# Feed-forward's first product from feature-major to token-major tiles in an encoder trunk

## What was changed

The first product becomes token-major too. The activations `gx` are held as 128x128 tiles, and 512 columns of the first weights stream, repacked on the host in groups of 512 columns. A group of four units gives 256 tokens by 512 hidden features in two banks. ScalarE rectifies them with the token's inverse root as its scale, and squares; VectorE turns the result by blocks of 32x32 into `turned`; ScalarE and VectorE split the turned tiles into `mid`, high and low, in the first two units of the next group. The last column group of `x` at each stage end, which TensorE turned, is turned by VectorE's blocks as well, and the inverse roots are spread over partitions for the mixers alone. In the stages ahead, the turning of a group starts a unit earlier, in the group's own last unit. The inner loop over units is unrolled.

```diff
         out_banks = ((ps_v[:], acc[0][:]), (scores_flat[0], scores_flat[1])) * 2
         ffn_banks = ((scores_flat[0], scores_flat[1]), (ps_v[:], acc[1][:])) * 2
-        chunk_banks = ffn_banks[:COL_GROUPS - 1] + ((ps_v[:], ps_aux[:]),)
-        turn_banks = (attn_flat, ps_o[:])
-        spread_bank = {N_MIX0: ps_aux[:], N_FFN0: ps_aux[:], N_MIX1: scores_flat[0], N_FFN1: ps_aux[:]}
+        up_banks = ((acc[0][:], attn_flat), (ps_o[:], ps_aux[:])) * 2
+        spread_bank = (ps_aux[:], scores_flat[0])
 
...
-            def norm_end(n, group):
-
-                squares(n, group, COL_GROUPS - 1)()
-                turned_hi(n, COL_GROUPS - 1)()
-
-            def hidden(u, w, m, f, k, o=0, ow=0, om=0, of=0):
-                def hi_hidden():
-                    act.wait_ge(squared, k + 1 + om)
-                    act.activation(mid[:, f + of, 0:SEQ], square[:], ACT.Copy).then_inc(mid_hi, 1)
-                narrow(u, w, o, ow, second=[hi_hidden])
-
-            def group(u, G, g, m, w, o=0, oG=0, om=0):
+            def rectify(J, u, oJ, o):
+
+                def step():
+                    act.wait_ge(inv_ready, (N_FFN0, N_FFN1)[J >= UP_GROUPS] + 1)
+                    act.wait_ge(hidden_turned, QUADS * J + QUADS * oJ)
+                    for t in range(QT):
+                        if t == 0:
+                            act.wait_ge(up_first_done, J + 1 + oJ)
+                        else:
+                            act.wait_ge(w_used, 2 * u + 2 - N0 + 2 * o)
+                        act.activation(hidden_tok[:, t, :], up_banks[J % COL_GROUPS][t], ACT.Relu,
+                                       scale=rstd_col[:, t:t + 1]).then_inc(rectified, 1)
+                    for t in range(QT):
+                        act.wait_ge(rectified, QT * J + t + 1 + QT * oJ)
+                        act.activation(hidden_tok[:, t, :], hidden_tok[:, t, :], ACT.Square).then_inc(squared, 1)
+                return step
+
+            def hi_hidden(J, g, oJ):
+
+                def step():
+                    act.wait_ge(hidden_turned, QUADS * (J + 1) + QUADS * oJ)
+                    for j in range(0, TILES, 2):
+                        f = TILES * g + j
+                        act.activation(mid[:, f:f + 2, 0:SEQ], turned[:, j:j + 2, :], ACT.Copy).then_inc(mid_hi, 2)
+                return step
+
+            def up_group(J, u, g, m, n, o=0, oJ=0, om=0):
+
+                start = [squares(n, groups_before(n) - 1, COL_GROUPS - 1)] if n is not None else []
+                before = [turned_hi(n, COL_GROUPS - 1)] if n is not None else []
+                if g:
+                    before = [hi_hidden(J - 1, g - 1, oJ)]
+                quarter(u, o, first=start)
+                quarter(u + 1, o, first=before)
+                quarter(u + 2, o)
+                quarter(u + 3, o, first=[rectify(J, u + 3, oJ, o)])
+
+            def down_group(u, G, g, J, m, o=0, oG=0, om=0):
                 for q in range(4):
-                    quarter(u + q, o)
-
-            norm_end(N_FFN0, G_OUT0 + COL_GROUPS - 1)
-            feed_forward(act, 0, hidden, group)
-            wide_stage(U_QKV1 - KT, G_OUT1 - COL_GROUPS, N_MIX1, (none, none, none, none))
-            norm_end(N_MIX1, G_OUT1 - 1)
+                    quarter(u + q, o, first=[hi_hidden(J, COL_GROUPS - 1, oG)] if (g, q) == (0, 1) else [])
+
+            def last_hidden(J):
+                return (none, dict(first=[hi_hidden(J, COL_GROUPS - 1, 0)]), none, none)
+
+            feed_forward(act, 0, up_group, down_group)
+            wide_stage(U_QKV1 - KT, G_OUT1 - COL_GROUPS, N_MIX1, last_hidden(UP_GROUPS - 1))
 
             def o_squares(h):
...
-                        u = u0 + 4 * g + q
+                        u, group = u0 + 4 * g + q, g0 + g
                         if g == 0 and q < 3:
                             quarter(u, **last[q])
                         elif q == 3:
-                            quarter(u, first=[add_group(u, g0 + g, g, banks)])
-                        elif q < 2:
-                            quarter(u, first=[turn_blocks(n, g0 + g - 1, g - 1, 2 * q)],
-                                    second=[turn_blocks(n, g0 + g - 1, g - 1, 2 * q + 1)])
+                            quarter(u, first=[add_group(u, group, g, banks), turn_x(n, group, g, 0)],
+                                    second=[turn_x(n, group, g, 1)])
+                        elif q == 0:
+                            quarter(u, first=[turn_x(n, group - 1, g - 1, 2)], second=[turn_x(n, group - 1, g - 1, 3)])
+                        elif q == 1:
+                            quarter(u, first=[turned_lo(n, g - 1)])
                         else:
-                            quarter(u, second=[turned_lo(n, g - 1)])
+                            quarter(u)
 
             def norm_end(n):
 
-                token_stats(n)()
-                turned_lo(n, COL_GROUPS - 1)()
+                group, g = groups_before(n) - 1, COL_GROUPS - 1
+                return (dict(first=[token_stats(n), turn_x(n, group, g, 2)], second=[turn_x(n, group, g, 3)]),
+                        dict(first=[turned_lo(n, g)]))
 
             none = dict()
             wide_stage(U_OUT0, G_OUT0, N_FFN0, out_banks,
                        (dict(first=[lo_attn(A_HEADS - 1)], second=[lo_mix(GROUPS - 1)]),
                         dict(first=[lo_att0(A_HEADS - 1)]), none))
-            norm_end(N_FFN0)
...
-            def hidden(u, w, m, f, k, o=0, ow=0, om=0, of=0):
-
-                def evac():
-                    sum_product(w, ow)
-                    dve.scalar_tensor_tensor(relu[:], summed, 0.0, rstd[:], ALU.max, ALU.mult).then_inc(scaled, 1)
-                    dve.wait_ge(scaled, w + 1 + ow)
-                    dve.wait_ge(mid_ready, m + om)
-                    dve.tensor_tensor(square[:], relu[:], relu[:], ALU.mult).then_inc(squared, 1)
-
-                def lo_hidden():
-                    dve.wait_ge(mid_hi, m + 1 + om)
-                    dve.tensor_tensor(mid[:, f + of, SEQ:], square[:], mid[:, f + of, 0:SEQ].bitcast(F32),
-                                      ALU.subtract).then_inc(mid_ready, 1)
-
-                n = {U_FF0: N_FFN0, U_FF1: N_FFN1}.get(u) if isinstance(o, int) else None
-                narrow(u, w, evac, o, first=[] if n is None else [token_rstd(n)], second=[lo_hidden])
-
-            def group(u, G, g, m, w, o=0, oG=0, om=0):
-                for q in range(4):
-                    quarter(u + q, o, first=[add_group(u + 3, G, g, chunk_banks, o, oG)] if q == 3 else [])
+
+            def turn_hidden(J, m, i, oJ=0, om=0):
+
+                def step():
+                    dve.wait_ge(squared, QT * (J + 1) + QT * oJ)
+                    if J % UP_GROUPS:
+                        dve.wait_ge(mid_ready, m + om)
+                    else:
+                        dve.wait_ge(gx_ready, KT * ((N_FFN0, N_FFN1)[J // UP_GROUPS] + 1))
+                    for j in range(QUADS):
+                        ins = dve.transpose(turned_blocks[j * QUAD:(j + 1) * QUAD, :, :, i, :],
+                                            hidden_blocks[i * QUAD:(i + 1) * QUAD, :, :, j, :])
+                    ins.then_inc(hidden_turned, 1)
+                return step
+
+            def lo_hidden(g, m, om=0):
+
+                def step():
+                    for j in range(0, TILES, 2):
+                        f = TILES * g + j
+                        dve.wait_ge(mid_hi, m + j + 2 + om)
+                        dve.tensor_tensor(mid[:, f:f + 2, SEQ:], turned[:, j:j + 2, :],
+                                          mid[:, f:f + 2, 0:SEQ].bitcast(F32), ALU.subtract).then_inc(mid_ready, 2)
+                return step
+
+            def hidden_end(J, g, m, oJ=0, om=0):
+
+                return (dict(first=[turn_hidden(J, m, 2, oJ, om)], second=[turn_hidden(J, m, 3, oJ, om)]),
+                        dict(first=[lo_hidden(g, m, om)]))
+
+            def up_group(J, u, g, m, n, o=0, oJ=0, om=0):
+
+                end = (none, none)
+                if g:
+                    end = hidden_end(J - 1, g - 1, m - TILES, oJ, om)
+                elif n is not None:
+                    end = norm_end(n)
+                quarter(u, o, **end[0])
+                quarter(u + 1, o, **end[1])
+                quarter(u + 2, o)
+                quarter(u + 3, o, first=[turn_hidden(J, m, 0, oJ, om)], second=[turn_hidden(J, m, 1, oJ, om)])
+
+            def down_group(u, G, g, J, m, o=0, oG=0, om=0):
+
+                end = hidden_end(J, COL_GROUPS - 1, m, oG, om) if g == 0 else (none, none)
+                quarter(u, o, **end[0])
+                quarter(u + 1, o, **end[1])
+                quarter(u + 2, o)
+                quarter(u + 3, o, first=[add_group(u + 3, G, g, ffn_banks, o, oG)])
 
             dve.wait_ge(qk_ready, 2 * A_HEADS)
-            feed_forward(dve, 0, hidden, group)
-            wide_stage(U_QKV1 - KT, G_OUT1 - COL_GROUPS, N_MIX1, ffn_banks, (none, none, none))
-            norm_end(N_MIX1)
```

(188 more changed lines are left out.)

39 lines of the change are left out of this document (16 added, 23 removed).

## The program it belongs to

```python
def sqrelu_mlp(h, w1, w2):                      # w1 2048 x 8192, w2 8192 x 2048
    return jnp.square(jax.nn.relu(h @ w1)) @ w2

for i in range(DEPTH):
    h = rmsnorm(x, norm_mix_g[i])
    x = x + mixer(h)                            # even_mixer or diff_attention
    x = x + sqrelu_mlp(rmsnorm(x, norm_ffn_g[i]), w_ff1[i], w_ff2[i])
return rmsnorm(x, norm_final_g)
```

## The kernel as it stood

| | before |
|---|---|
| median of three runs | 2156.89 us |
| profiled execution, its own time | 2157.42 us |
| span of its profile | 2155.6 us |
| TensorE busy, matmul / weight load | 2145.7 us (100%) / 1829.0 us (85%) |
| VectorE busy / ScalarE busy | 1454.7 us (67%) / 1022.2 us (47%) |
| granted TensorE clock over the span | 0.999 |
| chain that ended last, TensorE's share | 96% |
| moved by DMA | 408.92 MB, 190 GB/s in the mean |

### Its profile

One profiled execution on the slowest core, in us unless ns is written; L12 is line 12 of the kernel. 1 busy time (PEld: TensorE's weight loads), 2 busy tenths in 40 slices (PEclk: granted clock), 3 DMA queues, 4 the chain that ended last, 5 costly groups with the idle time before them and its releaser, 6 DMA issues.

```text
span 2155.6 us, 30911 instructions
## 1 busy us (share of the span) xinstructions
PE 2145.7 (100%) x11086; PEld 1829.0 (85%) x11086; DVE 1454.7 (67%) x2095; ACT 1022.2 (47%) x1430; POOL 15.1 (1%) x28
## 2 busy tenths in 40 slices
PE   9999999999999999999999999999999999999998
PEld 8888888888888888888888888888888888888887
DVE  7777778755754665677777777787646656755754
ACT  6445445544543443444545545555434434534543
POOL 1000000000000000000000000000000000000000
PEclk9999999999999999999999999999999999999999
DMA  9654456555555555555544544555555555555553
GB/s 330 233 175 158 162 190 216 193 195 189 184 194 194 194 187 190 189 195 194 179 175 174 176 167 165 195 187 186 194 196 189 187 192 193 191 194 183 191 195 117
DMA packets 63569, 408.92 MB, mean 190 GB/s; under 512 B 6678, under 2 KB 12566, under 8 KB 15483
## 3 DMA queue, kind: packets, MB, share of 16 engines
q1 hardware_dynamic: 60304, 402.42, 52.1%
q10 hardware_dynamic: 2730, 3.55, 0.5%
q0 software_dynamic: 448, 1.77, 0.2%
HBM read 405.58 MB, written 2.14 MB: 189 GB/s over the span
## 4 chain that ended last, share of the span: by engine, by line
PE 96%; DVE 2%; issue 1%; ACT 1%; POOL 0%; POOLq 0%; DVEq 0%; ACTq 0%
PE acc L1127 32%; PE acc L1131 16%; PE ps_scores L1159 6%; PE ps_scores L1160 6%; PE ps_scores L1161 6%; PE ps_v L1159 4%; PE ps_v L1160 4%; PE ps_v L1161 4%; PE acc L1159 2%; PE acc L1160 2%; PE acc L1161 2%; PE ps_aux L1159 2%; PE ps_aux L1160 2%; PE ps_aux L1161 2%; PE ps_scores L1216 1%; PE ps_o L1216 1%
## 5 line engine op out<-in xcount | busy, mean ns | idle before, releaser
L682 DVE TENSOR_TENSOR w_lo<-raw,w_hi 128x1024 fp32r<-128x1024 f32 x744 | 908.6, 1223 | 445.6 <-ACT w_hi L373 441.8
L373 ACT ACTIVATE w_hi<-raw 128x1024 fp32r<-128x1024 f32 x744 | 787.2, 1059 | 610.9 <-PE ps_scores L1161 241.6
L1127 PE MATMUL acc<-gx,w_hi 128*128 128x512 f32 x3008 | 947.6, 396 | 0.0
L1131 PEld LDWEIGHTS acc<-gx,w_lo 128*128 128x128 f32 x3008 | 565.0, 188 | 133.4
L1131 PE MATMUL acc<-gx,w_lo 128*128 128x256 f32 x3008 | 591.5, 278 | 0.0
L1127 PEld LDWEIGHTS acc<-gx,w_hi 128*128 128x128 f32 x3008 | 460.2, 189 | 3.1 <-issue 1.2
L1159 PE MATMUL ps_scores<-w_hi,mid 128*128 128x512 f32 x640 | 249.0, 389 | 0.0
L1160 PE MATMUL ps_scores<-w_lo,mid 128*128 128x512 f32 x640 | 249.0, 389 | 0.0
L1161 PE MATMUL ps_scores<-w_hi,mid 128*128 128x512 f32 x640 | 249.0, 389 | 0.0
L380 ACT ACTIVATE copied<-acc 128x256 f32<-128x256 f32 x188 | 72.0, 383 | 318.3 <-PE acc L1131 318.3
L715 DVE TENSOR_TENSOR head<-acc,copied 128x256 f32<-128x256 f32 x188 | 79.9, 425 | 177.4 <-ACT copied L380 175.1
(11 more groups left out here) (204 smaller groups left out, 1672.8 us busy)
## 6 DMA issues: line engine op xcount, KB each, us to landing
raw<-weights_dram SPq DMA_DIRECT2D x372, 1024.0 KB, 4.8
raw<-opening_dram SPq DMA_DIRECT2D x5, 512.0 KB, 8.4
bias<-bias_line SPq DMA_DIRECT2D x2, 1024.0 KB, 10.5
x<-x_tok_dram SPq DMA_DIRECT2D x2, 1024.0 KB, 11.9
bias<-bias_line ACTq DMA_DIRECT2D x2, 1024.0 KB, 10.7
raw<-opening_dram SPq DMA_DIRECT2D x5, 256.0 KB, 5.6
bias<-x_fm_dram SPq DMA_DIRECT2D x5, 256.0 KB, 8.5
bias<-bias_line SPq DMA_DIRECT2D x2, 512.0 KB, 13.1
```

What stands on the lines that cost most here:

```text
L373: act.activation(w_hi[:, n % RING, :], raw[:, u % RAW_SLOTS, part * HALF:(part + 1) * HALF], ACT.Copy).then_inc(hi_ready, 1)
L682: dve.tensor_tensor(w_lo[:, n % RING, :], raw[:, u % RAW_SLOTS, part * HALF:(part + 1) * HALF], w_hi[:, n % RING, :].bitcast(F32), ALU.sub ...
L1127: pe.matmul(acc[w % 2][:], w_hi[:, n % RING, j * P:(j + 1) * P], gx[:, kt, :], start=kt == 0, stop=False)
L1131: ins = pe.matmul(acc[w % 2][:, SEQ:], w_lo[:, n % RING, i * P:(i + 1) * P], gx[:, kts[i], 0:SEQ], start=False, stop=kts[i] == KT - 1)
```

## Timing with the edit

New time over old: 0.9899, so faster.

The changed kernel takes 2135.55 us (median of four runs, 2135.15 to 2135.64), the kernel before 2157.2 us in the same comparison: a ratio of 0.9899, 95% interval 0.9882 to 0.9916, 21.7 us less. The forecast was 2137 us, within 2133 to 2146.

A forecast was written before the change was run, and what follows sets the result against it. TensorE, busy for 100% of the span at full clock, was taken as the bound. From 2156.9 us, 16.9 us for eight blocks and some 3.5 us of work leaving TensorE gave 2136.5; forecast 2137 us, within 2133 to 2146.

The forecast's parts named there:

- The step from two stages of one trace to the change: Feed-forward's first product: eight blocks take the second product's token-major form, 2.11 us less each, 16.9 us in all.
- The work that left TensorE: At three stage ends, 24 transposes of x (about 3 us) and two of three inverse-root spreads go: some 3.5 us.
- What was added: New work on VectorE and ScalarE: VectorE has 18.2 us in each 21.8 us group of four units and keeps up.
- The chain from the product's end to the held-back half: At a group's end: second relu, two squares, four transposes, then the low half, done some 5 us after the product's end.
- the smallest margin of the halves: At a group's end: the next halves of split weights keep about 2.5 us of margin before TensorE needs them.
- VectorE's share of a group: In one group of four units, VectorE's work takes 18.2 us of 21.8 us, 83%.
- The way in which it could have ended slower: Margin used up: 1.3 us of waiting at each of 32 groups costs 42 us, giving 2178 us; chance of slower 0.08.

## Afterwards

### Why the prediction was right

**The main cause.** Feed-forward's first product gives TensorE 24 matmuls with 24 loads of held tiles for a unit of weights, where the feature-major form gave it 32, at the same 12,288 columns and the same clock. A block of sixteen units fell from 89.16 to 87.04 us; eight blocks make 17.0 of the 21.7 us. That the number of matmuls does it, and not the work around them, was shown from both sides. The new form with one of its three matmuls cut into two halves, hence 32 again, takes 89.17 us a block and 2153.42 us in all. The old form with each pair of 256-column matmuls replaced by one of 512, hence 24, takes 87.04 us a block and 2140.36 us in all, with its evacuation and its loops unchanged. One further matmul, with its load, costs 2.12 us / 128 = 16.6 ns in this order of widths; it streams nothing extra. With nearly all matmuls of the first product cut into halves, the price of one was 13.3 ns, so it is no constant. No run parts the matmul from the load that comes with it.

The page "TensorE: Matmul & The Clock Gate" of the Trainium skill, in its section on the back-to-back issue gap, gives the columns at 2.4 GHz plus about 2.5 ns for an isolated matmul. By that page of the Trainium skill the 1,024 further matmuls would have been worth an estimated 2.6 us; the measured 17 us decides. The same section of the Trainium skill has about 131 ns for each 512-column matmul in a sustained stream. This case's float32r matmuls of 512 columns start 227 ns apart (87.04 us / 384), so neither figure fits here: by the blocks of 512 and of 256 columns it is 0.417 ns a column and 13.3 ns a matmul.

**The step from two stages of one trace to the change.** The prediction took the price of the new form from the second product, which already ran token-major, and that of the old one from the first product next to it. It gave 2.11 us a block; 2.12 us was measured, in all five blocks that neither open a feed-forward nor have a stop in them. Comparing the two forms as wholes, in one kernel, at one clock, needed no model of a matmul. A sum by columns would have found no gain, since they are equal, and one by the records' matmul durations would have misled, since those overlap.

**The work that left TensorE, predicted at 3.5 us.** This work is 24 transposes of x and two spreads of the inverse root. Right in kind, too small: the two blocks that open feed-forward became shorter by 2.24 and 2.26 us beyond the usual 2.12, and the values of layer 1 by 1.43 us, in all 5.9 us. Before, TensorE's timeline at the first of these places was

```profile
349.19 0.40 PE L1131 MATMUL acc<-gx,w_lo 128*128 128x256 f32 x2
350.19 0.66 PE L1209 MATMUL ps_attn_t<-ident,x 128*128 128x128 f32 x4 [0.60 <-DVE x L789]
350.68 0.60 PE L1209 MATMUL ps_o<-ident,x 128*128 128x128 f32 x4
351.04 0.70 PE L1127 MATMUL acc<-gx,w_hi 128*128 128x512 f32 x2
351.58 0.40 PE L1131 MATMUL acc<-gx,w_lo 128*128 128x256 f32 x2
351.82 0.62 PE L1127 MATMUL acc<-gx,w_hi 128*128 128x512 f32 x2
...
353.90 0.61 PE L1197 MATMUL ps_aux<-ident,rstd_col 128*128 128x128 f32 x4
354.27 0.71 PE L1127 MATMUL acc<-gx,w_hi 128*128 128x512 f32 x2
```

The transposes take 0.85 us (350.19 to 351.04) and the spread 0.37 us (353.90 to 354.27). With 0.79 us of transposes at the values, that is 3.2 us in the three places, near the predicted 3.5. What the sum left out is the wait ahead of the transposes, for the last addition to x: 1.00 us from start to start where two such matmuls take 0.23, so 0.77 us in each of the two blocks. The rest are late starts: 0.08 us at each of three turns from one kind of work to the next in a block (351.04 to 351.82 is 0.78 us where four matmuls take 0.70), and 0.6 us at the values, where one load of a held tile stood 0.49 us for the addition to x. The block transposes on VectorE have three units of time for the same turn, because TensorE needs those rows only in the fourth quarter.

**What was added, predicted to stay off the path.** It did. The chain from the product's end to the held-back half was put at 5 us and took 5.1; the smallest margin of the halves was put at 2.5 us and is 2.0; VectorE's share of a group was put at 83% and is 81% (17.72 of 21.76 us). With four more transposes behind every group, 57 us of VectorE, the kernel took 2140.15 us: the first product's blocks grew by 0.02 us at most, the margin of their halves just used up, and about 0.56 us was lost at each of eight chunk ends, where the last hidden tiles came late. The way in which it could have ended slower, by waits for split weights, was real, then; the tightest place is another one, the chunk's end, with 1.5 us in the trace of the change.

**What the sum did not have.** A stop of TensorE of 1.65 us in the third chunk of layer 1, which took back part of the extra gain. It waits for nothing that the profile shows. So 20.4 us were predicted and 21.7 measured: 2.4 us too little for the work that left TensorE, 0.5 us in the stages ahead and the second product's blocks, 0.1 us in the blocks' price, less 1.65 us for that stop. That the sum came within 1 us of the measured time is in part luck, since misses of 3.0 and 1.65 us stand against each other; the 17 us of the blocks are not.

### What to carry to other kernels

When TensorE is busy all the time, count its matmuls as well as its columns: at the same columns, the form with fewer and longer ones was faster by 2.4% of the stage here (13 to 17 ns for each matmul, with its load, that fell away), and one kernel that runs both forms side by side gives the price without a model. Such a change pays only while the engines that take the new work keep their hand-overs ahead; read the margin off the trace (when the result is ready against when TensorE wants it), at the chain's tightest place and not by the engine's share of busy time. Work moved off TensorE also takes along the waits that stood in front of it.

### Not expected of the hardware

The one stop of TensorE, by its timeline after the change:

```profile
1778.24 0.39 PE L1228 MATMUL ps_attn_t<-w_hi,gx 128*128 128x512 f32 x1
1778.46 0.39 PE L1226 MATMUL ps_attn_t<-w_hi,gx 128*128 128x512 f32 x1
1780.31 0.39 PE L1227 MATMUL ps_attn_t<-w_lo,gx 128*128 128x512 f32 x1 [1.46 <-issue]
```

It lies 2 us into the second pass of the loop over chunks. The three other kernels with the new form have one such stop each, also early in a second pass (idle 1.9 us in layer 1 with one matmul cut, 1.2 us in layer 1 with more transposes, 2.7 us in layer 0 with all matmuls cut); the two with the old form, whose first product runs in an inner loop of four units, have none. The trace speaks for late instructions. The queue that brings instructions (q8 in the profile) moved 77 packets after the change and 58 before. In each of the four kernels with a stop, one of its packets, of 16 KB, starts 2.2 to 2.5 us before TensorE goes on; after the change it is the one at 1778.05, which takes 0.90 us, and TensorE goes on at 1780.31. In the second pass of layer 0 (695.85 to 869.93) this queue moves nothing, and there is no stop; in that of layer 1 it moves 8 packets. Moving packets is not enough for a stop: in layer 0 of the kernel with one matmul cut it moves 8 as well, and there is none. So the cause is likely but not shown; no run here takes the jump away. The Trainium skill ("Runtime: NRT & Kernel Launch", instruction fetch mechanics) says that a taken branch to a place outside the fetched window stalls the engine until it is brought in. The packets above agree with that, but no run here shows that this is such a stop.

A wait of TensorE is longer than the idle time that the records put down to it. With the hidden tiles late that is 0.27 us, while the starts had moved by 0.43 us. The matmul before it is recorded as 0.39 us long, 0.16 us more than the 0.23 us after which the next one usually starts, and the idle time counts from that recorded end. A wait is therefore read from the starts. The start behind it came another 0.1 us late, which nothing here explains.

The price of a further matmul does not fall on that matmul alone. By the starts in a block of the run with one matmul cut, the two of 256 columns together take 230.5 ns, 3.8 more than one of 512, and each of the two of 512 columns beside them takes 233.1 ns where it takes 226.7 among its like: 3.8 + 2 x 6.4 = 16.6 ns. Why matmuls of 512 columns start later next to shorter ones, no run here shows.
